# A hybrid Mamba-2 and attention trunk: chunk states computed ahead of the outputs, convolution taps that run past a block's end, a bias add on another engine

## The diff under test

Four things change. In the mixer, TensorE computes the states of all four chunks of a group first, then the outputs of all four in one step; ScalarE keeps the copies of the states between chunks in a new buffer `mid`, and the two PSUM banks hold first the states, then the outputs. In the convolutions, the accumulators are 3 or 2 columns wider, ScalarE starts with tap 0, and VectorE's taps run over all 512 columns of the projection at shifted places, so that the columns beyond the block's end collect what belongs to the next block; GpSimd copies these columns out and back in, for four tiles at a time, and VectorE's correction, GpSimd's part of it and ScalarE's copy of the last columns are gone. (The ConvFFN's taps and ScalarE's step there change as those of the mixer do.) The add of the attention's output bias moves from GpSimd to VectorE. All five strings of `ORDER` are new.

```diff
 ORDER = {
...
-    macc = sb("macc", [128, 4, TB], F32)
+    maccw = sb("maccw", [128, 4, TB + 4], F32)
...
+    def y_bank(b, h):
+        return solo(b, 6 + h, 2 + h)
@@ TensorE @@
-        def ssd_out(b, g, t):
...
-            last.then_inc(*y_mm.by(b, g, t))
-            bk = solo(b, 6, 2)
-            pe.wait_ge(*xe_v.of(b, g))
-            pe.wait_ge(*b_a.of(b, g))
-            pe.bank(bk, pf_v.of(b, g, t))
-            e.matmul(ps[:, bk, 0:256], Btok[:, t, :], xE[:, t, :]).then_inc(*st_mm.by(b, g, t))
-            yield "y", b, g, t
+        def states(b, g):
+
+            xE, Btok = buf(b, g, "xE"), buf(b, g, "Btok")
             pe.wait_ge(*xe_v.of(b, g))
             pe.wait_ge(*b_a.of(b, g))
+            for t in R4:
+                bk = y_bank(b, t // 2)
+                if t % 2 == 0:
+                    pe.bank(bk, pf_v.of(b, g, t + 1))
+                e.matmul(ps[:, bk, t % 2 * 256:t % 2 * 256 + 256], Btok[:, t, :], xE[:, t, :]).then_inc(*st_mm.by(b, g, t))
+            yield "st", b, g
+
+        def ssd_out(b, g):
+            Wt, Cs, xtok = (buf(b, g, n) for n in ("Wt", "Cs", "xtok"))
+            pe.wait_ge(*wc_v.of(b, g, 1))
+            pe.wait_ge(*cs_v.of(b, g, 1))
+            pe.wait_ge(*x_a.of(b, g))
+            pe.wait_ge(*pb_a.of(b, g, 2))
+            pe.wait_ge(*(pb_a.of(b - 1, g, 3) if b > 0 else zero_v.of(1)))
+            for t in R4:
+                yb = y_bank(b, t // 2)
+                if t % 2 == 0:
+                    pe.bank(yb, y_v.of(b, g, t // 2, 1))
+                prev = prevB[:, g * 256:(g + 1) * 256] if t == 0 else mid[:, t - 1, :]
@@ ScalarE @@
-                        e.activation(acc[:, i, :], ps[:, bk, :], AF.Identity, bias=C("cb", j), scale=C("cw3", j))
-                        if b > 0:
-                            act.wait_ge(*hfm_p.of(b - 1, 8))
-                        e.activation(halo_m[:, j, :], ps[:, bk, TB - 3:TB], AF.Copy).then_inc(*c_acc.by(b, g, i))
+                        if p is not None and p[0] < NBLK - 1:
+                            act.wait_ge(*mout_p.of(*p))
+                        e.activation(acc[:, i, 3:TB + 3], ps[:, bk, :], AF.Identity, bias=C("cb", j), scale=C("cw0", j)).then_inc(*c_acc.by(b, g, i))
...
                     act.wait_ge(*pf_v.of(b, g, t))
-                    act.wait_ge(*y_mm.of(b, g, t))
-                    e.activation(prevB[:, gs], prevF[:, gs], AF.Copy).then_inc(*pb_a.by(b, g, t))
+                    if t < 3:
+                        if (b, g) != (0, 0):
+                            act.wait_ge(*y_mm.of(*GROUPS[GROUPS.index((b, g)) - 1], 1))
+                        dst = mid[:, t, :]
+                    else:
+                        act.wait_ge(*y_mm.of(b, g, 1))
+                        dst = prevB[:, gs]
+                    e.activation(dst, prevF[:, gs], AF.Copy).then_inc(*pb_a.by(b, g, t))
@@ VectorE: mixer @@
-                        e.tensor_tensor(acc[:, 0:3], acc[:, 0:3], fix_m[:, j, :], OP.add).then_inc(*tap_v.by(b, g, i, 0))
-                        yield "fix", b, g, i
-                        for k in (2, 1, 0):
-                            s = 3 - k
-                            dve.wait_ge(*tap_v.of(b, g, i, s - 1))
-                            e.scalar_tensor_tensor(acc[:, s:TB], ps[:, bk, 0:TB - s], C(f"cw{k}", j), acc[:, s:TB],
-                                                   OP.mult, OP.add).then_inc(*tap_v.by(b, g, i, s))
+                        for k in (1, 2, 3):
+                            v = acc[:, 3 - k:3 - k + TB]
+                            if k == 1:
+                                dve.wait_ge(*c_acc.of(b, g, i))
+                                dve.wait_ge(*min_p.of(b, g))
+                            else:
+                                dve.wait_ge(*tap_v.of(b, g, i, k - 2))
+                            e.scalar_tensor_tensor(v, ps[:, bk, :], C(f"cw{k}", j), v, OP.mult, OP.add).then_inc(*tap_v.by(b, g, i, k - 1))
...
+        def att_bias():
+            for b in RB:
+                bob = f32v(att(b)["hkv"][:, 8:12, :]).rearrange("p a n -> p (a n)")
+                for t in R4:
+                    v = xr[b % 2][:, t, :]
+                    dve.wait_ge(*bo_in.of(b))
+                    dve.wait_ge(*an_a.of(b, t, 3))
+                    e.tensor_tensor(v, v, bob, OP.add).then_inc(*bo_p.by(b, t))
+                    yield "bo", b, t
@@ GpSimd @@
+        def conv_edge():
...
+                    if (p := group_before(b, g)) is not None:
+                        pool.wait_ge(*sil.of(*p, 3))
...
+                    e.tensor_copy(acc[:, :, 0:3], edge_m[:, g]).then_inc(*min_p.by(b, g))
+                    yield "min", b, g
+                    if b == NBLK - 1:
+                        continue
+                    pool.wait_ge(*tap_v.of(b, g, 3, 1))
+                    pool.wait_ge(*min_p.of(b, g))
+                    e.tensor_copy(edge_m[:, g], acc[:, :, TB:TB + 3]).then_inc(*mout_p.by(b, g))
+                    yield "mout", b, g
+
+        def ffn_edge():
...
+                for n in range(6):
+                    j0, m = 4 * n, min(4, NFC - 4 * n)
+                    facc_free(b, l, n, m)
+                    pool.wait_ge(*(fout_p.of(b - 1, l, n) if b > 0 else edge_p[1].of(1)))
+                    e.tensor_copy(faccw[:, 0:m, 0:2], edge_f[:, l, j0:j0 + m, :]).then_inc(*fin_p.by(b, l, n))
+                    yield "fin", b, l, n
...
```

More of the change, by code:

```diff
@@ new lines @@
+sssoooooioooiooiooiffifififffifsfsiffffiifffsisisfffsiisffsiifsfsisisfsfiffisfisifsfffiisfsfsfsfsifsisfsffiifsfsisfsisfi
+sfsisffiisfssisisffsfsifsifffiisfssiissifsisfsffiiffssisfsisfisisfsfiisfssssfsfsfsfnfnnnaaaasaaaaaaaisaaaoaaaoaaaaoaaaaa
+oaaaaiaiiaaiaoaoaaoaaoaaxaaiaiaaaxaiaaaxaxsiaaaiaixaaaxiiaxxaasssixsxsiixxsisffffiifffffsfffffsfsffffffffisffffffsffffff
+ffsffiifsfffsffffiffffffsffsfsffsfsfisisffffsiifsiifffsffsissiisifsfsififfffiffffsffsfsffsffsffffsfsffsifffffsiififfiffs
+fsisisffsissiffffiifsfisfisfsisfffsisisfisfsfsfssfsffsffsfffffsfffisffffnononnioaaaaoaaaaaiaaaaiaaaaaaaaoaaaaaaoaaaaoaao
@@ new lines @@
+xxfxxxxfffxfffffffffffffffffffffffffffffffffffffffffffffffffffffffffffffffffffff""",
+    "ACT": """
+hhhhhhhhhhhhhhhcchhhhhhczzczzzzcssczcssczsszzzcbzbcbccssbsssggzzbzzbgbcgzzssscsggsbcbczbzbzzzzgcssssscgggccbgbzzzbbzzzcs
+ssbcgscggscgzzbzzbzczbgcbssscssgggzbczbgbzzzzbcssscssggcczbzzbzzzbggssssgsgbgbbgbhhhbgghgghhhhhhhhhhhhffffffffffffffffhh
+ccfhhhhhhfffccsufffzfssccusfsccfsbbbzfscbsgscfsgcufcsggfzbbffbccubsssfggsfcscggfbbbfzsuscgfscgsfscbgcgbubbzssbcsggcssggc
+cbbbtzssbccssggsccggbbbzbscssggcscscggbtbbzsbsgssgsgngnnnnbnnnnnnnnnnnbbqqqqllhlhlhhhgghqhgqgllhbqqqhlhlhhqqqllllqqllqqq
@@ new lines @@
+ffuuffffffufufufffuufffffuuufffffuuuuffuudddddddd""",
+    "POOL": """
+hhlmmmmmmmmhhmhhmssmmssmsmsmhhsfssmmssssmhhfmsmhsmshmfmsshhffsmssmssshmmhsssmhssmhmmmsssmmmmmmmlmmsffffllhmhffflmlfhmsss
+sfhmffllhfssffmsshmmmllffsssshhfmmffllmflsfmshsshmffsssshhmfmfshmfmssfmshffmmmsssshffsffssmfffffmmmhfhhfffslhhfssfssfllf
+fffllfffffllfflfflffflfllffhfssffhfssfffffsssfhhsffsslhfhflsfflffsfllfffllfssfslsffhlfhfhflssslfflsffhsffsssffffsshfsffh
+ffffffffhffsfffhlsssffhfflslflfsflfsslfsflfflfhfflfffllssslsffhfffffsfsssffhssssllhlllsssslllllllsssssssllllllllllllllll
@@ L253 @@
+llllllll""",
     "SP": """
[L254 to L257, removed]
+xdedddededdxeeedxdddeexxvvvdvvvvevdddddveevvvveddvvvavevvdedvvvevvedtvvttvvtvvmadmvdmvvdmmeddmmmmmmmdemmedmooooedmccmmoo
@@ L361 @@
 RING_AT = {r: {key: j for j, key in enumerate(plan)} for r, plan in PLANS.items()}
-COPY_PASS = 1
-COPIED_AT = {TILE[key[1:]]: (r, j) for r in "fm" for j, key in enumerate(PLANS[r]) if key[0] == COPY_PASS}
+COPY_PASS = {"m": 1, "f": 1}
+COPIED_AT = {TILE[key[1:]]: (r, j) for r in "fm" for j, key in enumerate(PLANS[r]) if key[0] == COPY_PASS[r]}
 def build(dumps=()):
@@ L580, in build @@
     wn_a = event("wn_a", product(NORM_W, R4, R4))
-    zero_v = event("zero_v", range(7))
+    zero_v = event("zero_v", R4)
     hs_v = event("hs_v", R4)
@@ L596, in build @@
     fh_v = event("fh_v", [(b, l, t) for b, l in NORM_F for t in R4])
-    gtap_v = event("gtap_v", [(b, l, j, k) for b, l in FFNS for j in range(NFC) for k in R3])
+    gtap_v = event("gtap_v", [(b, l, j, k) for b, l in FFNS for j in range(NFC) for k in R2])
     u_v = event("u_v", [(b, l, j) for b, l in FFNS for j in range(NFC)])
@@ L610, in build @@
     stm_p = event("stm_p", product(RB, R8, R4))
-    hfm_p = event("hfm_p", product(RB, range(9)))
-    hff_p = event("hff_p", [(b, l, k) for b, l in FFNS for k in R4])
+    edge_p = [event(f"edge{n}", R2) for n in "mf"]
+    min_p = event("min_p", product(RB, R8))
+    mout_p = event("mout_p", product(range(NBLK - 1), R8))
+    fin_p = event("fin_p", [(b, l, n) for b, l in FFNS for n in range(6)])
+    fout_p = event("fout_p", [(b, l, n) for b, l in FFNS if b < NBLK - 1 for n in range(6)])
     bo_p = event("bo_p", product(RB, R4))
@@ new lines, in ssd_out @@
+        def ssd_out(b, g):
[10 more added lines that the diff above has]
```

(119 more changed lines are left out.)

201 lines of the change are left out of this document (64 added, 137 removed).

## What the kernel has to compute

```python
def causal_dwconv(x, w, bias):               # width 4 in the mixer, 3 in the ConvFFN
    # out[t] = sum_k w[k] * x[t - (W-1) + k]
    ...
    return out + bias

# mixer, per group of 4 heads and per chunk of the sequence
states = jnp.einsum("bclgn,bclge,bclgep->bcgepn", Bc, decay_to_end, xd)
def step(state, inp):
    dec, new = inp
    return state * dec[..., None, None] + new, state
_, prev = lax.scan(step, init, ...)          # prev: the state that enters each chunk
y_off = jnp.einsum("bclgn,bcgepn->bclgep", Cc, prev) * jnp.exp(a_cum)[..., None]
y = (y_diag + y_off).reshape(b, c * L, h, p)

# layer 1: x = x + mixer(norm(x)); x = x + conv_ffn(x)
# layer 2:
x = x + att @ w_o[i] + b_o[i]
x = x + conv_ffn(x, ...)

def conv_ffn(x, norm_g, w_in, conv_w, conv_b, w_down):
    h = rms_norm(x, norm_g)
    gate, val = jnp.split(h @ w_in, [FFN_DIM], axis=-1)
    gate = causal_dwconv(gate, conv_w, conv_b)
    return (jax.nn.silu(gate) * val) @ w_down
```

## Baseline

| | |
|---|---|
| time, median of 3 runs | 2136.01 us (2127.84 to 2136.32) |
| profiled execution: its own time | 2128.87 us |
| profiled execution: span of the slowest core (core 3) | 2127.1 us |
| spans of the other cores | 2082.4 to 2118.1 us |
| TensorE busy | 1866.8 us (88%) |
| VectorE busy | 1405.5 us (66%) |
| ScalarE busy | 1221.5 us (57%) |
| GpSimd busy | 266.3 us (13%) |
| mean granted TensorE clock, core 3 | 0.941 |

### Its profile

The page is one execution under the profiler, slowest core; times in us unless marked ns, Lnnn a source line. Parts: engine busy times, 40 slices in busy tenths (PEclk is TensorE's granted clock), DMA queues, the critical chain, the costliest instruction groups (busy, mean ns, idle before and its releaser), DMA issues.

```text
span 2127.1 us, 34180 instructions; the slowest of 8 cores (2082.4 to 2127.1 us)
## 1 busy us (share of the span) xinstructions
PE 1866.8 (88%) x10024; PEld 837.7 (39%) x10024; DVE 1405.5 (66%) x2384; ACT 1221.5 (57%) x2158; POOL 266.3 (13%) x434
## 2 busy tenths in 40 slices
PE   5777978997879999996797978899988799899999
PEld 2333434443424444442342433344433244443444
DVE  6797657786667766674768646488765465684462
ACT  4888556657647564473566735366555443666430
POOL 1122112212110111111201011100102000010000
PEclk9898889998889999998899999999999899899999
DMA  8685689889355869997973599964423054243444
GB/s 174 130 154 98 127 163 207 165 170 203 71 146 112 151 149 210 229 232 177 238 162 127 107 228 228 230 203 157 147 88 118 21 174 157 91 129 104 145 152 145
DMA packets 111060, 330.58 MB, mean 155 GB/s; under 512 B 14752, under 2 KB 33312, under 8 KB 110880
## 3 DMA queue, kind: packets, MB, share of 16 engines
q0 software_dynamic: 31392, 113.65, 33.5%
q1 hardware_dynamic: 79488, 214.74, 31.0%
HBM read 375.60 MB, written 66.39 MB: 208 GB/s over the span
## 4 chain that ended last, share of the span: by engine, by line
PE 61%; DMA 17%; DVE 8%; issue 7%; ACT 5%; SPq 1%; POOL 0%; DVEq 0%; ACTq 0%; POOLq 0%
PE ps_ps L705 35%; PE ps_ps L902 11%; DMA sb_ring_fw<-w 5%; DMA w<-sb_ring_fw 5%; PE ps_ps L858 4%; DMA sb_Er<-er_scr 3%; PE ps_ps L1035 2%; DVE sb_macc L1523 2%; DMA sb_facc<-pos 1%; DMA as_scr<-sb_Btok 1%; PE ps_ps L809 1%; PE ps_ps L700 1%; PE ps_ps L1010 1%; PE ps_ps L992 1%; PE ps_ps L816 1%
## 5 line engine op out<-in xcount | busy, mean ns | idle before, releaser
L705 PE MATMUL ps_ps<-sb_hF,sb_ring_fw 128*128 128x512 bf16 x2464 | 564.3, 384 | 20.9 <-DMA sb_ring_fw<-w 14.7
L705 PE MATMUL ps_ps<-sb_hM,sb_ring_mw 128*128 128x512 bf16 x1536 | 375.5, 391 | 28.2 <-DVE sb_macc L1518 11.8
L705 PEld LDWEIGHTS ps_ps<-sb_hF,sb_ring_fw 128*128 128x128 bf16 x2464 | 240.0, 99 | 312.1 <-issue 46.7
L902 PE MATMUL ps_ps<-sb_ring_fw,sb_uF 128*128 128x512 bf16 x1408 | 326.6, 385 | 11.0 <-DVE sb_xR L1672 5.8
L1646 DVE SCALAR_TENSOR_TENSOR sb_facc<-ps_ps,sb_cst,sb_facc 128x511 f32<-128x511 f32 x352 | 262.6, 746 | 20.7 <-DVE sb_facc L1641 0.5
L1285 ACT ACTIVATE sb_facc<-ps_ps,sb_cst 128x512 f32<-128x512 f32 x176 | 136.3, 776 | 226.9 <-PE ps_ps L705 226.4
L1523 DVE SCALAR_TENSOR_TENSOR sb_macc<-ps_ps,sb_cst,sb_macc 128x511 f32<-128x511 f32 x336 | 250.1, 744 | 15.0 <-DVE sb_macc L1518 0.5
L705 PEld LDWEIGHTS ps_ps<-sb_hM,sb_ring_mw 128*128 128x128 bf16 x1536 | 147.7, 100 | 207.6 <-issue 63.7
L902 PEld LDWEIGHTS ps_ps<-sb_ring_fw,sb_uF 128*128 128x128 bf16 x1408 | 135.8, 99 | 172.8 <-issue 28.8
L1661 DVE TENSOR_TENSOR sb_uF<-sb_uF,ps_ps 128x512 bf16<-128x512 bf16 x176 | 119.6, 682 | 95.3 <-PE ps_ps L705 87.8
L1850 POOL DMA_DIRECT2D sb_ring_fw<-w x152 | 83.2, 547 | 594.9 <-PE ps_ps L705 257.0
(11 more groups left out here) (263 smaller groups left out, 2682.3 us busy)
## 6 DMA issues: line engine op xcount, KB each, us to landing
sb_ring_fw<-w POOLq DMA_DIRECT2D x152, 512.0 KB, 10.8
sb_ring_fw<-w SPq DMA_DIRECT2D x142, 512.0 KB, 3.7
w<-sb_ring_fw SPq DMA_DIRECT2D x76, 512.0 KB, 11.7
sb_ring_mw<-w SPq DMA_DIRECT2D x74, 512.0 KB, 5.4
sb_ring_mw<-w POOLq DMA_DIRECT2D x64, 512.0 KB, 8.8
w<-sb_ring_mw SPq DMA_DIRECT2D x32, 512.0 KB, 9.6
sb_Er<-er_scr SPq DMA_DIRECT2D x28, 512.0 KB, 8.6
sb_xR<-x SPq DMA_DIRECT2D x16, 512.0 KB, 6.4
```

The lines of the kernel that those rows point to most:

```text
L705: last = e.matmul(ps[:, bk, :], w[:, kc, :], src[:, kc, :], start=(kc == 0), stop=(kc == 7))
L902: mm = e.matmul(ps[:, bk, :], uF[:, k, t * 128:(t + 1) * 128], w[:, m % 4, :], start=(k == 0), stop=(k == NFC - 1))
```

## Measured

Change in run time: -5.9%.

The change takes the kernel from 2131.93 us to 2005.64 us: a ratio of 0.9407, with an interval of 0.9357 to 0.9457. That is 126 us; 2108 us was predicted, with a range down to 2070 us. So the direction was right and the size was not.

The account below looks back on a forecast made before the run. TensorE, busy 88% of the span, was taken to bound the kernel. Gains of 25 and 8 us, less about 5 us for bias and perhaps 5 us for edge copies, plus a little clock, gave 2108 us, range 2070 to 2145.

Parts of the forecast that it names:

- the clock: Where TensorE no longer pauses, a little clock was to be given back; no separate size was stated.
- the sum: All gains and costs over the kernel, with a little clock given back, come to about -25 to -30 us.
- The largest term: In the mixer's chunk step, two thirds of TensorE's 37.3 us wait for ScalarE's state copy goes: 25 us.
- The convolutions: Removed first-column correction and last-column copy are worth little off the path; 8 us of TensorE's 11.8 us mixer correction wait goes.
- The bias: Attention's output bias, moved to VectorE: 16 adds at twice 686 ns, estimated 22 us, about 5 us seen by TensorE.
- The strongest way to the other side: Convolution edge sets and shared PSUM banks: a third of roughly 80 sets stopping TensorE 2 us adds 53 us; slower 0.22.

## Looking back

### Why the prediction was wrong

The prediction said that TensorE bounds the kernel, that the change is worth only the idle time of TensorE that it takes away, that it would no longer stand for the copy of the state, that the convolution work taken off VectorE and ScalarE lies off the path, that the clock gives "a little" back, and that the sum is 25 to 30 us. The time fell by 126 us, from 2131.93 to 2005.64 us, a ratio of 0.9407.

**The main cause** is that the new program and the new order of steps gain only together. The four corners were measured, as ratios to the kernel before: the old program in the new order 1.013, the whole new program in the old order 0.9975 (0.9911 with the steps of the states pulled together), both together 0.9407. So the new order alone costs 1.3%, the program alone gives 0.25%, which is not clear of noise, or 0.9%, and together they give 5.9%. What they take away together is pauses of TensorE, and with the pauses the time that it ran at 1.2 GHz: 249 us of that before and 127 us after on the slowest core, while the time at 2.4 GHz stayed (1848 and 1843 us). By core, the order alone leaves 178 to 225 us at 1.2 GHz, the program alone, with the state steps together, 192 to 239 us, and both together 103 to 127 us. Of the two program parts that were put back in the new order, the chunk states ahead of the outputs are worth more: without them the ratio is 0.9913, so 5.1 of the 5.9 points are gone, though this holds a misfit, since the old chunk's steps had to be placed in an order not made for them. In the old order the same part alone made the kernel 0.9% slower, or neither slower nor faster (1.0003) with the state steps together.

**The step that failed** is the sum: it priced the change by the wait rows of the lines that it edits, put TensorE's busy time at nothing and the clock at a little, and did not ask what the new order does. The idle time of TensorE fell by 75.7 us, where the terms come to 23 us net, and its busy time by 52.1 us.

- The largest term was the 37.3 us that TensorE stood for the state's copy, of which 25 us were taken as gone. By the number that is about right: 33 us went (37.3 to 4.6 us). But the mechanism, that the new chunk step takes the wait away, is not what the runs show: with the chunk part alone in the old order TensorE stood 68 us at the outputs, 27 us with the state steps together, and the longest single wait, 18.7 us, fell to 1.7 us with the new order alone and stayed at 12 us or more in every run in the old order. So the number came out near by luck.
- TensorE's busy time fell by 52.1 us (1866.8 to 1814.7 us) with the same 10024 products. Some 36 us of it are the clock's by the estimate from the traces: it was busy for 159.0 us at 1.2 GHz before and 86.4 us after, and a projection takes 427 ns there instead of 216 ns. The prediction's sum left 2 to 7 us for the clock. The other 16 us go with the fewer visits to the small products: the time in which only output or state products were in TensorE fell from 60.9 to 45.5 us. With the outputs cut into three visits the ratio was 0.9481 instead of 0.9407, though part of that is a new wait for the second state.
- Idle time fell on lines that the program parts leave as they were: the wait of TensorE for the weights of one ring from 19.9 to 6.6 us, for rows of the norms from 15.4 to 9.4 us. With the whole program in the old order and its state steps pulled together, these stood at 32.3 us (20.0 and 21.1 us on two other cores) and 17.6 us; with the old program in the new order there was none for these weights, and 9.5 us for the norms. They are the new order's, and only with the new program did that order pay: with the old one TensorE stood 40.4 us at the outputs until VectorE had read the outputs before them.

**The convolutions** were priced at 8 us, as work off the path. The wait that was to shrink did not: TensorE stood 18.9 us for the accumulators before and 20.6 us after. Alone in the old order the convolutions are worth nothing (ratio 0.9995), as far as that goes as argued; but in the new order, with the states ahead, putting them back costs 1.3% of the time before, some 27 us. VectorE's time that nothing waited for in the one arrangement is waited for in the other: there the accumulators kept TensorE waiting for 38.7 us with the old convolutions and 20.6 us with the new ones. The states ahead may be enough for that, without the new order: with them in the old order, convolutions and bias together are worth 0.9 to 1.2%, though which of the two was not run. A price read off the profile before was taken for the arrangement after.

**The bias** on VectorE was sized at twice 686 ns an add. It took 1218 ns an add, 19 us in all, and ended as no row among TensorE's waits. What it is worth was not run by itself.

**The strongest way to the other side**, that sets of four tiles stop TensorE for the edge copies and that states and outputs share two banks, did not come about in the size feared. TensorE's waits at the states and outputs come to 9.8 us in all after the change. VectorE's first taps stood 4.5 us in all for GpSimd's copies in the feed-forward part and 0.3 us in the mixer, in the trace after:

```profile
L1663 DVE SCALAR_TENSOR_TENSOR sb_faccw<-ps_ps,sb_cst,sb_faccw 128x512 f32<-128x512 f32 x352 | 260.7, 748 | 104.7 <-ACT sb_faccw L1310 87.5 <-POOL sb_faccw L1927 4.5 <-DVE sb_faccw L1663 0.9
L1541 DVE SCALAR_TENSOR_TENSOR sb_maccw<-ps_ps,sb_cst,sb_maccw 128x512 f32<-128x512 f32 x336 | 248.7, 747 | 44.3 <-ACT sb_maccw L1143 31.3 <-DVE sb_maccw L1541 0.5 <-POOL sb_maccw L1908 0.3
```

**What stays open.** What in the new order, other than the closeness of the state steps (0.6% with the whole program in the old order, the chain of states falling from 10.2 to 7.6 us a group), carries the rest was not isolated. That pauses bring the lower clock with them is read from their order in the traces; no run changes the one without the other. A program carried over into an order that was not made for it has steps at places that were chosen for this study; some of the misfit of the mixed arrangements may come from these places.

### What to carry to other kernels

Where every engine runs a fixed sequence, a change of the program and a change of the sequence are one change: price them together, since each alone may measure as nothing or as a loss. A wait row gives what one wait costs in the order at hand; it says neither what the same products cost in fewer visits, nor what the pause costs in clock behind it, nor what waits elsewhere vanish when the sequence is laid anew. And work taken off an engine that nobody waits for was worth nothing by itself here (0.9995), but 1.3% with the other parts in place, so such parts are to be measured again after each other.

### What the runs showed of the hardware

GpSimd's adds slowed VectorE. In the kernel before, GpSimd adds the bias (128x1024, 2.3 to 2.8 us an add); VectorE's products of two operands in SBUF took 0.69 us, but 2.8 us where they met these adds, while its products with one operand in PSUM stayed at 0.68 us beside them (timeline of the kernel before, start and duration in us):

```profile
1619.45 10.65 POOL L1909 TENSOR_TENSOR sb_xR<-sb_xR,sb_uF 128x1024 f32<-128x1024 f32 x4 [41.91 <-DMA sb_uF<-bo]
1619.56 2.84 DVE L1764 TENSOR_TENSOR sb_uF<-sb_fln,sb_cosT 128x512 f32<-128x512 bf16 x1
1622.33 0.68 DVE L1768 TENSOR_TENSOR sb_uF<-ps_ps,sb_sinT 128x512 f32<-128x512 f32 x1
...
1625.08 2.82 DVE L1764 TENSOR_TENSOR sb_uF<-sb_fln,sb_cosT 128x512 f32<-128x512 bf16 x1
```

After the change, with the bias on VectorE, all 30 products of that line took 681 to 687 ns. The Trainium skill, page "SBUF — State Buffer", section "Who interferes with whom", says that a VectorE instruction with two SBUF inputs contends with a GpSimd instruction that reads SBUF, and that one with at most one SBUF input, outside the modes that use two ports, does not. This case's trace agrees: 2.84 us for the one, 0.68 us for the other, beside the same adds.
